# Earlier dots and sums in the second leg of a fused two-layer encoder, key scores of each layer's first block in two parts, and later parameter loads

**Profiler page.** The page is one execution under the profiler, slowest core; times in us unless marked ns, Lnnn a source line. Parts: engine busy times, 40 slices in busy tenths (PEclk is TensorE's granted clock), DMA queues, the critical chain, the costliest instruction groups (busy, mean ns, idle before and its releaser), DMA issues. The chain is left out here.

```text
span 3625.4 us, 30271 instructions
## 1 busy us (share of the span) xinstructions
PE 1808.7 (50%) x10176; PEld 887.2 (24%) x10176; DVE 2256.9 (62%) x5758; ACT 251.3 (7%) x683; POOL 2323.2 (64%) x2067
## 2 busy tenths in 40 slices
PE   5835362646445562456545465274635465233333
PEld 4324130413223230132214122051313123000000
DVE  5367858685667748574576756767576765755420
ACT  1200100011000100001100010000000010000000
POOL 0005667677676767465677676767777676777763
PEclk9667575767667675677666666576767667656667
DMA  6427899999999999999999999999999999999996
GB/s 247 192 104 296 286 407 342 373 363 385 397 327 359 383 394 339 391 416 417 385 403 355 339 383 394 343 354 362 390 390 356 361 358 409 346 395 410 409 357 232
DMA packets 314669, 1282.61 MB, mean 354 GB/s; under 512 B 34954, under 2 KB 35210, under 8 KB 303506
## 3 DMA queue, kind: packets, MB, share of 16 engines
q0 software_dynamic: 294912, 1073.87, 78.1%
q1 hardware_dynamic: 18740, 201.83, 13.5%
q10 hardware_dynamic: 864, 4.99, 0.3%
HBM read 1272.16 MB, written 8.39 MB: 353 GB/s over the span
## 5 line engine op out<-in xcount | busy, mean ns | idle before, releaser
L781 DVE CUSTOM_DVE_ANT_0 ringU<-ringU,h2g 128x1024 f32<-128x1024 f32 x1024 | 1225.1, 1224 | 884.5 <-DMA ringU<-in_peer_u,idx_g 749.1
L232 POOL DMA_INDIRECT ringV<-in_peer_v,idxP x1024 | 1186.6, 1159 | 515.1 <-issue 282.4
L467 PE MATMUL py<-ringV,wm 128*32 128x512 f32 x4096 | 805.7, 927 | 1220.4 <-DMA ringV<-in_peer_v,idxP 1133.8
L222 POOL DMA_INDIRECT ringU<-in_peer_u,idx_g x960 | 1067.9, 1112 | 474.6 <-issue 281.8
L467 PEld LDWEIGHTS py<-ringV,wm 128*32 128x32 f32 x4096 | 158.0, 146 | 1721.3 <-issue 1629.0
L539 PE MATMUL pj<-hT,wring 128*128 128x128 f32 (+1 forms) x2560 | 318.6, 289 | 9.4 <-ACT hT L314 6.2
L539 PEld LDWEIGHTS pj<-hT,wring 128*128 128x128 f32 (+1 forms) x2560 | 309.5, 199 | 44.7 <-issue 27.2
L222 POOL DMA_INDIRECT ringU<-in_peer_u,idx_w x64 | 64.0, 1000 | 284.4 <-DVE gate_w L1262 262.4
L706 PE MATMUL pj<-wring,mixT 128*128 128x512 f32 x256 | 117.7, 619 | 0.7 <-ACT mixT L314 0.7
L482 PE MATMUL pj<-ident,wk 128*128 128x128 f32 x168 | 43.9, 365 | 143.6 <-DVE wk L1143 102.7
L807 DVE TENSOR_TENSOR py<-py,g2g 128x1024 f32<-128x1024 f32 x8 | 9.9, 1232 | 149.4 <-PE py L467 149.4
(11 more groups left out here) (293 smaller groups left out, 1938.2 us busy)
## 6 DMA issues: line engine op xcount, KB each, us to landing
wring<-in_w_in SPq DMA_DIRECT2D x28, 2048.0 KB, 10.4
wring<-in_w_mod SPq DMA_DIRECT2D x24, 2048.0 KB, 12.5
wring<-in_w_out SPq DMA_DIRECT2D x16, 2048.0 KB, 10.3
wring<-in_peer_w_q SPq DMA_DIRECT2D x16, 2048.0 KB, 10.9
ringV<-in_peer_v,idxP POOLq DMA_INDIRECT x1024, 6.9
ringU<-in_peer_u,idx_g POOLq DMA_INDIRECT x960, 7.6
wring<-in_w_in SPq DMA_DIRECT2D x8, 784.0 KB, 7.7
x_mix<-xs SPq DMA_DIRECT2D x8, 512.0 KB, 12.0
```

What stands on the lines that cost most here:

```text
L222: pool.indirect_dma_start(out=ringU[k % NR][:, :], out_offset=None, in_=ux, in_offset=bass.IndirectOffsetOnAxis(ap=idx[:, k:k + 1], axis=0 ...
L232: pool.indirect_dma_start(out=ringV[r % NR][:, :], out_offset=None, in_=vx, in_offset=bass.IndirectOffsetOnAxis(ap=idx[:, at:at + 1], axis=0),
L467: mm = t.matmul(py[32 * j:32 * j + 32, c * 512:(c + 1) * 512], wm[e % 2][:, at:at + 32], ringV[(4 * m + j) % NR][:, c * 512:(c + 1) * 512] ...
L781: v.tensor_tensor_reduce(out=ringU[k % NR][:, :], in0=ringU[k % NR][:, :], in1=h2g[:, :], scale=1.0, scalar=0.0, op0=ALU.mult, op1=ALU.add ...
```

**Starting point.**

| what | value |
|---|---|
| median of 3 runs | 3603.93 us (3598.64 to 3617.67) |
| profiled execution, its time | 3627.34 us |
| its span | 3625.4 us |
| VectorE busy | 2256.9 us (62%) |
| TensorE matmul busy | 1808.7 us (50%) |
| GpSimd busy | 2323.2 us (64%) |
| DMA moved | 1282.61 MB, mean 354 GB/s |
| one dot on VectorE (L781) | 1224 ns, 1024 of them |
| one gather of U / V issued by GpSimd (L222 / L232) | 1112 / 1159 ns |
| leg 0 | 0 to about 268 us |
| leg 1 | about 268 to 627 us |

**Task.**

```python
h = rms_norm(x, norm1_g[l]) * (1.0 + sc1) + sh1
proj = h @ w_in[l]                       # split into the three groups
x = x + g1 * (mix @ w_out[l])
h = rms_norm(x, norm2_g[l]) * (1.0 + sc2) + sh2
x = x + g2 * peer_ffn(h, ...)
# peer_ffn, a block of 128 tokens:
q = h @ w_q                              # keys' scores, top 16 of each half,
...                                      # then top 16 of the pairs: 8 x 16 experts
act = gelu(einsum('tkd,td->tk', peer_u[e], hx))     # the "dots"
out = einsum('tk,tkd->td', g * act, peer_v[e])      # the "sums"
```

**Patch.** Leg 1 gets tables of its own. 64 dots are done by the stage "states" (30 before), so the GELU, the gates and the transposition of the weights stand around the gate of the state-space group instead of at heads 4 to 6, and the sums begin with the picks of the keys (19 steps by then, where the 16 steps that leg 1 doesn't have are counted). The other legs keep their tables. In leg 0 and leg 4 (the first block of each layer), the scores of the expert keys are computed and searched in two parts of four heads; the first part stands inside the second query projection. In leg 0 the load of the parameter table moves behind the first four parts of the modulation, and that of a gain behind the first two.

```diff
+DOTS_SECOND = {"start": 8, "projected": [0, 28, 36, 46], "states": 64, "gated": 72, "scored": 76,
+               "picked": [76 + (r + 1) * 10 // 16 for r in range(16)], "heads": [86 + (h + 1) * 16 // 8 for h in range(8)],
+               "values": 104, "x1": 105, "queries": 113, "routing": [116, 118, 120, 122, 124, 126, 127]}
+MIX_SECOND = {"start": 16, "projected": [16] * 4, "states": 16, "gated": 16, "picked": 19,
+              "heads": [19, 20, 20, 21, 21, 22, 22, 23], "values": 24, "x1": 25, "h2": 25, "queries": [26, 27], "routing": 30}
...
-def dots_by(b, stage, i=None):
-    n = (DOTS_FIRST if is_first(b) else DOTS)[stage]
+def dots_by(g, stage, i=None):
+    n = (DOTS_SECOND if g == 1 else DOTS_FIRST if g % NB == 0 else DOTS)[stage]
...
                     if is_first(b):
-                        parameter_loads(a, l)
+                        if l > 0:
+                            parameter_loads(a, l)
+                            gain_load(a, l)
                         a.wait_ge(S["params"], 16)
                         a.activation(cols[:, CACT:CACT + 8], c_in, ACT.Exp, scale=-1.0).then_inc(S["cc_exp"], 1)
-                        modulation(0, MOD_EARLY)
+                        if l == 0:
+                            modulation(0, 2)
+                            gain_load(a, l)
+                            modulation(2, MOD_EARLY)
+                            parameter_loads(a, l)
+                        else:
+                            modulation(0, MOD_EARLY)
...
                     mm.then_inc(S["z_ps"], 1)
+                    if g == 1:
+                        t.wait_ge(S["bu_used"], 1)
+                        weights_turned(pw[:, 1536:1664], 0)
+                        t.wait_ge(S["wT_sb"], 1)
...
-                        if u is not None and h == turnover(b) + 2:
+                        if g > 1 and h == turnover(b) + 2:
                             weights_turned(pw[:, 1536:1664], 0)
...
+                    def key_scores(heads):
+
+                        for half in range(2):
+                            for f in heads:
+                                mm = t.matmul(pw[:, (half * 8 + f) * 128:(half * 8 + f + 1) * 128],
+                                              pr[64 * half:64 * half + 64, f * 128:(f + 1) * 128],
+                                              kT[64 * half:64 * half + 64, :], start=True, stop=True)
+                        mm.then_inc(S["s_ps"], 1)
 
                     for n in range(2):
                         wt = weights()
                         for f in range(4):
                             mm = across(pj[n][:, f * 128:(f + 1) * 128], wt, 512, f * 128, 128)
+                            if is_first(b) and n == 1 and f == 0:
+                                t.wait_ge(S["pq_sb"], 1)
+                                key_scores(range(4))
                         mm.then_inc(S["pq_ps"], 1)
...
+                    key_scores(range(4, 8) if is_first(b) else range(8))
...
-                    gathered(dots_by(b, "states"))
+                    gathered(dots_by(g, "states"))
+                    if g == 1:
+                        activate(0)
...
-                    gathered(dots_by(b, "gated"))
+                    if g == 1:
+                        weigh(0)
+                    gathered(dots_by(g, "gated"))
...
+                    nparts = 2 if is_first(b) else 1
+                    for part in range(nparts):
+                        fields = [8 * half + 4 * part + f for half in range(2) for f in range(8 // nparts)]
+                        v.wait_ge(S["s_ps"], part + 1)
+                        for f in fields:
+                            note(v.max(v16[:, f, 0:8], s16[:, f, :]))
...
```

More of the change, by code:

```diff
@@ L81, in seen, with mix_by @@
     return (b + 1) * T
-def dots_by(b, stage, i=None):
-    n = (DOTS_FIRST if is_first(b) else DOTS)[stage]
+def dots_by(g, stage, i=None):
+    n = (DOTS_SECOND if g == 1 else DOTS_FIRST if g % NB == 0 else DOTS)[stage]
     return n if i is None else n[i]
-def mix_by(b, stage, i=None):
-    n = (MIX_FIRST if is_first(b) else MIX)[stage]
+def mix_by(g, stage, i=None):
+    n = (MIX_SECOND if g == 1 else MIX_FIRST if g % NB == 0 else MIX)[stage]
     return n if i is None else n[i]
@@ L194, in parameter_loads, with gain_load @@
             eng.dma_start(par[:, :], A["par"][l]).then_inc(S["par_in"], 16)
+        def gain_load(eng, l):
             eng.dma_start(hh[:, :], A["norm1_g"][l].partition_broadcast(128),
@@ L324, in modulation @@
                             copy(modb[:, n * 512:(n + 1) * 512], pw[:, 1024 + (n % 2) * 512:1536 + (n % 2) * 512], "mod_sb")
-                            columns(mix_by(b, "mod", n))
+                            columns(mix_by(g, "mod", n))
                 if mixers:
                     if is_first(b):
-                        parameter_loads(a, l)
+                        if l > 0:
+                            parameter_loads(a, l)
+                            gain_load(a, l)
                         a.wait_ge(S["params"], 16)
                         a.activation(cols[:, CACT:CACT + 8], c_in, ACT.Exp, scale=-1.0).then_inc(S["cc_exp"], 1)
-                        modulation(0, MOD_EARLY)
+                        if l == 0:
[5 more added lines that the diff above has]
+                            modulation(0, MOD_EARLY)
                     a.wait_ge(S["x_in"], 16)
                     a.activation(pr[:, 512:1536], xs[:, :], ACT.Square, accum_out=col(SS1)).then_inc(S["ss1"], 1)
-                    columns(mix_by(b, "start"))
+                    columns(mix_by(g, "start"))
                     for n in range(2):
@@ L343, in leg @@
                         if n < 3:
-                            columns(mix_by(b, "projected", n))
+                            columns(mix_by(g, "projected", n))
                     copy(kiT_all[:, bass.ds(b * T, T)], pj[1][:, 128:256], "ki_cached")
@@ L350, in leg @@
                                     allow_slow_non_contiguous=True).then_inc(S["gain2_in"], 16)
-                    columns(mix_by(b, "states"))
+                    columns(mix_by(g, "states"))
+                    if g == 1:
+                        squashed(0)
                     a.wait_ge(S["ckvT_ps"], 1)
@@ L360, in leg @@
                     a.activation(wk[:, 256:512], wk[:, 256:512], ACT.Tanh, scale=GELU_S).then_inc(S["glu_th"], 1)
-                    columns(mix_by(b, "gated"))
+                    columns(mix_by(g, "gated"))
                     a.wait_ge(S["z_ps"], 1)
@@ L365, in leg @@
                                      scale=0.5, bias=bgh[:, j:j + 1]).then_inc(S["z_th"], 1)
+                    if g == 1:
+                        turned(0, pw[:, 1536:1664])
                     if is_first(b):
@@ L378, in leg @@
                                          scale=AHD ** -0.5 / SLOPES[2 * i + n]).then_inc(S["qa_sb"], 1)
-                    columns(mix_by(b, "picked"))
+                    columns(mix_by(g, "picked"))
                     def evac_p(h):
@@ L400, in leg @@
                             evac_p(h - 1)
-                        if u is not None and h == turnover(b) + 2:
+                        if g > 1 and h == turnover(b) + 2:
                             turned(0, pw[:, 1536:1664])
-                        columns(mix_by(b, "heads", h))
-                        if u is not None and h == turnover(b):
+                        columns(mix_by(g, "heads", h))
+                        if g > 1 and h == turnover(b):
                             squashed(0)
@@ L408, in leg @@
                     copy(mixT[:, 512:1024], pw[:, 1536:2048], "yc_sb")
-                    columns(mix_by(b, "values"))
+                    columns(mix_by(g, "values"))
                     a.wait_ge(S["x1_ready"], 2)
-                    columns(mix_by(b, "x1"))
+                    columns(mix_by(g, "x1"))
                     a.activation(hT[:, :], xs[:, :], ACT.Square, accum_out=col(SS2)).then_inc(S["ss2"], 1)
-                    columns(mix_by(b, "h2"))
+                    columns(mix_by(g, "h2"))
                     for n in range(2):
@@ L416, in leg @@
                         copy(hT[:, n * 512:(n + 1) * 512], pj[n][:, :], "h2T_sb")
-                    columns(mix_by(b, "queries", 0))
+                    columns(mix_by(g, "queries", 0))
                     for n in range(2):
@@ L421, in leg @@
                         if n == 0:
-                            columns(mix_by(b, "queries", 1))
+                            columns(mix_by(g, "queries", 1))
                     for _ in range(2):
-                        columns(mix_by(b, "routing"))
+                        columns(mix_by(g, "routing"))
                     a.wait_ge(S["top_ready"], 1)
@@ L518, in modulation @@
                                  start=False, stop=True).then_inc(S["mod_ps"], 1)
-                        mix(mix_by(b, "mod", n))
+                        mix(mix_by(g, "mod", n))
                 if u is not None:
@@ L528, in leg @@
```

(102 more changed lines are left out.)

**Forecast.** Leg 1 was taken as limited first by VectorE and gathers that can't be issued, then by the DMA engines. Savings of 31 us in leg 1 and 5 + 3 in leg 0, 39 us, led to 3565 us, range 3546 to 3590.

**Effect.** The edit cost 1.3% of the run time.

The change made the kernel slower: 3650.30 us median of ten runs (3644.18 to 3670.18) against 3607.81 us (3598.64 to 3618.57) before, a ratio of 1.0129 with a 95% interval from 1.0107 to 1.0150. The profiled execution took 3654.9 us, span 3652.9 us.

What follows compares the result with a forecast made beforehand.

Steps and rivals of the forecast that it cites:

- DMA stands at 0.68 and 0.71 around the picks because the V ring is full and no sum can start: Leg 1, attention scores and picks: VectorE busy 38 of 40 and 19 of 20 us, DMA share low from a full V ring.
- The front part grows by 27 us of moved dots less the gaps they fill, 12 to 15 us net: Leg 1 before the output projection: 22 more dots at 1.22 us, about 27 us, partly filling gaps; 12 to 15 us net.
- the 57.9 us of waits for U rows: Whole of leg 1 before the change: VectorE's eleven waits for U rows, claimed to supply most of the 31 us saving.
- The part behind gives back 45 us: Leg 1 behind the output projection: 22 U and 24 V gathers fewer, 61 us of DMA, counted as about 45 us.
- Leg 1 saves about 31 us net: Whole of leg 1: 45 us saved behind the output projection less 14 us added in front, about 31 us shorter.
- The strongest way to the other side: Leg 1: VectorE becomes the whole chain, waiting for U rows and V sums; front grows 45 us and more, 3612 us.
- Leg 0 saves 5 + 3 us: Leg 0: 5 us less waiting for key scores, 3 us from the 1.4 MB table no longer competing with first weights.
- Leg 4 gives nothing: Leg 4, first block of layer two: no saving expected from the change, 0 us in the sum.

**Why the prediction was wrong.**

Forecast were 3565 us (3546 to 3590) and a shorter leg 1; measured were 3650 us and a leg 1 that is 72 us longer. The main cause is a circular wait in leg 1's attention heads, each engine waiting for the next one's step: a dot (VectorE's work on one gather of U rows) needed a U gather that was queued behind four V gathers; these needed the step of sums that TensorE does in the same pair of heads; the next step of sums needed heads that VectorE couldn't start before its dots. So VectorE stood still for about 17 us, four times. VectorE's waits for U rows in the heads went from 22.2 to 69.4 us. Moving four U gathers ahead of V gathers, with all tables kept, took the heads from 111 to 68 us and the kernel from a ratio of 1.0129 to the kernel before down to 0.9979 (3605.5 us); one more step of sums ahead gave 67 us and 1.0014.

- *DMA stands at 0.68 and 0.71 around the picks because the V ring is full and no sum can start.* The shares are right, the reason is wrong. The V ring was empty: the first V gather was issued at 422.1 us. GpSimd waited for dots to free U buffers, 32.6 us from 340 to 400 us, while VectorE was busy 57 of the 60 us. Dots done earlier brought the V gathers forward, and the share around the picks rose to 0.94 and 0.99 as hoped.
- *The front part grows by 27 us of moved dots less the gaps they fill, 12 to 15 us net.* This is the step that failed. Up to the output projection leg 1 grew by 108 us (203.8 to 312.1). I count 25 us for the 22 dots (1.15 us from one to the next in a run of them), 47 us for the circle in the heads, 21 us of further waits of VectorE in front of them (43 against 22.5), and 13 us of waiting for the output projection (13.6 against none), 106 us in all. The dots filled one gap, 9.4 us of waiting for TensorE in the input projections, and opened 31 us of waits for U rows in front of the heads (36.8 against 6.0). I had read the 57.9 us of waits for U rows as time that more dots in front would use; but 22.2 us of them lay in the heads and 35.7 behind, and a dot that waits for its row leaves no room for another that needs a row too. Nor was the circle all: with four U gathers moved ahead, which removes it, this part still took 264.3 us, 60 more than before the change. My reading of these waits is that a ring of 8 rows can't feed a run of 20 dots while weights load as well.
- *The part behind gives back 45 us.* Nearly right: 36.7 us (151.5 to 114.8). The 22 U gathers went ahead as counted, but 20 V gathers and not 24 (40 issued before the output projection instead of 20).
- *Leg 1 saves about 31 us net.* Would have failed without the circle too. With the circle taken out by the changed order leg 1 is 20 us longer than with the leg-1 part undone (373.8 against 354.1 us), and legs 1 and 2 together take 772.4 us against 772.1. The gap in DMA time around the picks was closed and another opened at the end of the leg, where VectorE's routing had no gathers left to hide (DMA share 0.79 over the last 67 us, against 0.96 over the last 97). Of what the end of leg 1 loses, leg 2 gets part back, since its first U rows wait 4 us and not 16.
- *The strongest way to the other side.* It had VectorE as the chain of the whole leg, with waits for V sums at the heads, the front 45 us longer and 3612 us. The place was right and the size far too small: the front grew by 108 us, and nothing in the sum stands for a wait that comes back with each pair of heads. VectorE wasn't overloaded there either; it was busy 27.6 of the heads' 110.9 us. The chance of 0.04 for a slower kernel was the worst number of the prediction.
- *Leg 0 saves 5 + 3 us.* Right in kind: leg 0 is 11.1 us shorter. The wait for the key scores fell by 7.9 us; what stands ahead of it came 3.7 us earlier, which I put down to the later parameter table, with 1.6 to 5.4 us in five profiled kernels. With these parts alone the kernel has a ratio of 0.9965 to before. *Leg 4 gives nothing.* Right: 471.9 and 472.6 us.

Not tried: what the 21 us of waits in front of the heads would do with fewer dots there. That they are the ring and the weights' loads is argued from the trace and not shown by a run. The 13 us of waiting for the output projection came back in each variant of the new tables (12.9 to 20.1 us), and no run here shows what makes them.

**What to carry to other kernels.**

Where two streams of gathers share one in-order queue and a counter table says when each consumer runs, write down for each wait which gather it needs, what stands ahead of that gather, and which engine frees it at which stage; if the answer is "this same stage", the round trip lies open at each repetition. One step of slack, or the awaited stream issued first, hid most of it here. The sign in a profile is a stretch in which neither any engine nor the DMA is busy for much of the time; the Trainium skill ("Perfetto Trace Analysis", section "Identifying Performance Opportunities") says that a gap that repeats on the engine that should be busy can mean too few buffers, and here the same gap of 17 us came four times, but with the same 8 buffers a changed order left no wait for a U row in those heads longer than 7.4 us. And count the gain of filling an idle stretch over the next stage as well: with the circle gone the same 270 MB took the same 772 us in two legs. Ask first which buffer holds the issuing engine up in the idle stretch: here it was the U ring, kept full by a busy VectorE, and not the V ring.

**What the runs showed of the hardware.**

- One dot lists 1.22 us (1224 ns), but in a run of them the next most often starts 1.14 or 1.15 us after the one before (320 times in the trace of the change; 1.27 or 1.28 us some 150 times), so the records overlap a little. By my estimate from these, 0.52 MB each 1.15 us is about 450 GB/s, more than the 365 to 426 GB/s of the 20 us stretches of legs 1 and 2 in which the DMA engines were busy at 0.99 or more, and quicker than GpSimd issued gathers (1.24 us apart). A run of dots at this pace overtakes its gathers.
- From the end of the sums' matmul records (487.21 + 3.31 = 490.52 us; the profile models these ends) to the issue of the gather that they release it was 0.3 us. The eight gathers were issued 1.24 us apart, and a U row landed and was used 6.5 us after its issue (495.75 to 502.25), so three quarters of the round trip of 15 us (487.21 to 502.25) is issue and landing.
